# Expert rows laid out by quarter and row, turned by VectorE in 32x32 blocks, with the first four tiles picked by one-hot columns

### Which function is being tuned?

```python
h = modulate(x1, norm2_g, shift2, scale2)        # rms_norm(x1) * (1 + scale2) + shift2
def routed_moe(h, router_w, router_b, w1, w3, w2):
    ...                                          # idx: two experts of one group per token, w: their weights
    gate = jnp.sum(jax.nn.one_hot(idx, N_EXPERTS, dtype=F32) * w[..., None], axis=1).astype(h.dtype)
    out = jnp.zeros_like(h)
    for e in range(N_EXPERTS):
        he = jax.nn.silu(h @ w1[e]) * (h @ w3[e])
        out = out + gate[:, e:e + 1] * (he @ w2[e])
    return out
x2 = x1 + gate2 * routed_moe(h, ...)             # then the final rms_norm
```

### Which lines change?

A row of `slots` is now laid so that a tile arrives with partition = quarter of the row times 32 plus the row. ScalarE copies it (`xq`), VectorE turns it in 32x32 blocks into a middle tile and scales it (`scale_x`), and shifts it into `XT` once the `up` before is through (`shift_x`). The 16 matmuls of `turn_x` are gone. `pick_x(n)` picks the rows of one of the first four tiles with the one-hot marks as stationary operand; tiles 2 and 3 are picked behind `up(0)`. A batch is loaded by four DMAs, one for each quarter, and the first loaded batch is the third one. The zeroing of `ysb` and two writes of zeros to `slots` are gone.

```diff
@@ TensorE
-            psX = open_(pe, ("X",), 1, 2, 3)
+            psX = [open_(pe, ("X", 0), 1, 2, 3), open_(pe, ("X", 1), 1, 4, 5), warm, open_(pe, ("X", 3), 1, 7, 8)]
...
-            def pick_x():
+            def pick_x(n):
                 pe.wait_ge(S_("x1_normed"), TL)
-                pe.wait_ge(S_("marked"), 1)
-                by_tile = psX[:, :].rearrange("p (n i r q) -> p n i r q", n=2, i=DQ // P, q=NQ)
-                for k in range(KD):
-                    for t in range(TL):
-                        ins = mmul(by_tile[:, :, k % 2, :, k // 2], yo[:, t, k * P:(k + 1) * P],
-                                   marks[:, t, :].rearrange("p (n r) -> p n r", n=2),
-                                   start=(k == 0 and t == 0), stop=(k == KD - 1 and t == TL - 1))
-                ins.then_inc(S_("x_turned"), 1)
-
-            def turn_x():
-                for i in range(DQ // P):
-                    for c in range(NQ):
-                        ins = mmul(psX[c * R:(c + 1) * R, i * P:(i + 1) * P],
-                                                  xq[:, i * P + c * R:i * P + (c + 1) * R], ident, start=True, stop=True)
-                ins.then_inc(S_("x_turned"), 1)
+                pe.wait_ge(S_("marked"), 1 + n // 2)
+                for t in range(TL):
+                    for q in range(NQ):
+                        ins = mmul(psX[n][q * R:(q + 1) * R, 0:DQ], marks[:, t, n * R:(n + 1) * R],
+                                   yo[:, t, q * DQ:(q + 1) * DQ], start=(t == 0), stop=(t == TL - 1))
+                ins.then_inc(S_("x_picked"), 1)
@@ up
-                                   XT[:, k % 2, k // 2, :], by_q[:, :, k, q, :], start=(k == 0), stop=(k == KD - 1))
+                                   XT[:, k, :], by_q[:, :, k, q, :], start=(k == 0), stop=(k == KD - 1))
                 ins.then_inc(S_("u_full"), 1)
-                if isinstance(j, int) and j == 0:
-                    pe.sem_inc(S_("x_turned"), 1)
-                    return
-                pe.wait_ge(S_("xq_ready"), j + 2)
-                pe.sem_inc(S_("pe_passed"), 1)
-                turn_x()
...
-            pick_x()
+            pick_x(0)
+            pick_x(1)
             pe.wait_ge(S_("tiles_known"), 1)
             hi = bound(1, 2)
             pe.wait_ge(S_("w_in0"), 48)
             up(0, 0)
+            pick_x(2)
+            pick_x(3)
@@ ScalarE
+            def picked_row(j):
+                act.wait_ge(S_("x_picked"), j + 1)
+                if j:
+                    act.wait_ge(S_("x_turned"), j)
+                run(xq, bank(("warm",) if j == 2 else ("X", j))[:, 0:DQ], ACT.Copy).then_inc(S_("xq_ready"), 1)
+
+            def x_row(j):
+                act.wait_ge(S_("x_turned"), PICKED - 1 + j)
+                act.wait_ge(S_("xrow_in"), ((j + 1) // BATCH) * (16 * NQ))
+                run(xq, xrow[:, bass.ds(((PICKED - 1 + j) & (AHEAD * BATCH - 1)) * DQ, DQ)], ACT.Copy).then_inc(S_("xq_ready"), 1)
...
             with act.Fori(1, n) as j:
                 act.wait_ge(S_("he_ready"), j)
                 gate(j)
-                act.wait_ge(S_("x_turned"), j + 2)
-                x_row(j + 2)
+                x_row(j)
@@ VectorE
-            v.tensor_tensor(marks, share[:, 0, :].unsqueeze(2).to_broadcast(n_places),
-                            places.unsqueeze(1).to_broadcast(n_places), ALU.is_equal).then_inc(S_("marked"), 1)
-            dve.wait_ge(S_("marked"), 1)
+            v.tensor_tensor(marks[:, :, 0:half], chosen(0), places_of(0), ALU.is_equal).then_inc(S_("marked"), 1)
+            v.tensor_tensor(marks_too, chosen(1), places_of(1), ALU.is_equal)
+            step(v.tensor_tensor(marks[:, :, half:2 * half], chosen(0), places_of(1), ALU.is_equal))
+            v.tensor_tensor(marks[:, :, half:2 * half], marks[:, :, half:2 * half], marks_too, ALU.add).then_inc(S_("marked"), 1)
+            dve.wait_ge(S_("marked"), 2)
...
-            v.memset(ysb, 0.0).then_inc(S_("y_ready"), 1)
+            dve.sem_inc(S_("y_ready"), 1)
...
-            def modulate_x(n):
-                dve.wait_ge(S_("x_turned"), n)
-                at = DQ if isinstance(n, int) and n == 1 else 0
-                v.tensor_tensor(XT, psX[:, at:at + DQ].rearrange("p (i r q) -> p i q r", q=NQ, r=R), A2, ALU.mult).then_inc(S_("x_scaled"), 1)
-                dve.wait_ge(S_("x_scaled"), n)
-                v.tensor_tensor(XT, XT, B2, ALU.add).then_inc(S_("x_ready"), 1)
+            def scale_x(j):
+                dve.wait_ge(S_("xq_ready"), j + 1)
+                if not (isinstance(j, int) and j == 0):
+                    dve.wait_ge(S_("x_ready"), j)
+                v.transpose(flat(x_mid), xq).then_inc(S_("x_turned"), 1)
+                dve.wait_ge(S_("x_turned"), j + 1)
+                v.tensor_tensor(x_mid, x_mid, by_row(modP[:, 0, :]), ALU.mult).then_inc(S_("x_scaled"), 1)
+
+            def shift_x(j):
+                if not (isinstance(j, int) and j == 0):
+                    dve.wait_ge(S_("u_full"), j)
+                dve.wait_ge(S_("x_scaled"), j + 1)
+                v.tensor_tensor(XT, x_mid, by_row(modP[:, 1, :]), ALU.add).then_inc(S_("x_ready"), 1)
...
+            scale_x(0)
+            shift_x(0)
+            scale_x(1)
             step(v.tensor_tensor(ra, oh, both(score), ALU.mult))
...
-            with dve.Fori(1, n) as j:
+            def tile(j, before=None):
+                shift_x(j + 1)
                 dve.wait_ge(S_("heT_ready"), j)
                 hidden(j)
-                modulate_x(j + 2)
                 dve.wait_ge(S_("down_full"), j)
                 turn_h(j)
-                out_rows(j)
+                out_rows(j, before)
+                scale_x(j + 2)
+
+            for j in range(1, RING + 1):
+                tile(j)
+            with dve.Fori(1, n - RING) as i:
+                tile(i + RING, i)
@@ GpSimd
             def load_x(b):
-                pool.dma_start(part(xrow, b, AHEAD).rearrange("p (i c) -> p i c", c=DQ),
-                               rows(b).rearrange("(i r) (q c) -> (r q) i c", i=BATCH, c=DQ)).then_inc(S_("xrow_in"), 16)
+                for q in range(NQ):
+                    pool.dma_start(part(xrow, b, AHEAD)[q * R:(q + 1) * R, :].rearrange("r (i c) -> r i c", c=DQ),
+                                   rows(b)[:, q * DQ:(q + 1) * DQ].rearrange("(i r) c -> r i c", i=BATCH)).then_inc(S_("xrow_in"), 16)
...
-            pool.wait_ge(S_("x_turned"), 1)
-            for b in range(1, AHEAD):
...
+            pool.wait_ge(S_("tiles_known"), 1)
+            pool.wait_ge(S_("x_picked"), PICKED)
+            first = PICKED // BATCH
+            for b in range(first, AHEAD):
...
-            pool.wait_ge(S_("y_ready"), 1)
-            for i in range(2):
-                if i:
-                    pool.wait_ge(S_("y_sent"), 16 * NQ)
-                send_y(XTILES // BATCH - 2 + i)
```

More of the change, by code:

```diff
@@ L60 @@
 AHEAD = 4
+PICKED = 4
 XTILES = 2 * T // ROWS_A_TILE + 2 * NE + 4 * BATCH
@@ L294, in build @@
         g2q = alloc(DQ)
-        XT = alloc(DQ // P, NQ, ROWS_A_TILE)
+        XT = alloc(KD, ROWS_A_TILE)
+        x_mid = alloc(KD, ROWS_A_TILE)
         assert top[0] <= phase_base
@@ L321, in build @@
         junk2 = alloc(D)
+        marks = junk2[:, 0:TL * PICKED * ROWS_A_TILE].rearrange("p (t s) -> p t s", t=TL)
         seat_of = alloc(NE)
@@ L324, in build @@
         order_i = alloc(NE).bitcast(I32)
-        pair = [view(top[0] - D - 3 * NE + n * NE * NE, (NE, NE)) for n in range(2)]
+        pair = [view(top[0] - D - 3 * NE + (2 + n) * NE * NE, (NE, NE)) for n in range(2)]
         xrow = yo.rearrange("p t d -> p (t d)")[:, 0:AHEAD * BATCH * DQ]
@@ L330, in build @@
         heT = alloc(NQ, ROWS_A_TILE)
-        marks = xq.rearrange("p (t s) -> p t s", t=TL)
-        places = heT.rearrange("p q r -> p (q r)")[:, 0:2 * ROWS_A_TILE]
+        marks_too = x_mid.rearrange("p k r -> p (k r)").rearrange("p (t s) -> p t s", t=TL)
+        places = heT.rearrange("p q r -> p (q r)")[:, 0:PICKED * ROWS_A_TILE]
         ysb = alloc(RING * DQ)
@@ L1825, in _ @@
             for t in range(TL):
-                run(yo[:, t, :].rearrange("p (k c) -> p k c", k=KD), xr[:, t, :].rearrange("p (c k) -> p k c", k=KD), ACT.Copy,
+                run(yo[:, t, :].rearrange("p (q k c) -> p q k c", q=NQ, k=KD), xr[:, t, :].rearrange("p (q c k) -> p q k c", q=NQ, k=KD), ACT.Copy,
                     scale=small[:, 24 + t:25 + t]).then_inc(S_("x1_normed"), 1)
-            act.wait_ge(S_("tiles_known"), 1)
-            n = act.value_load(first_tile_i[0:1, NE:NE + 1], min_val=1, max_val=XTILES - 4)
+            def picked_row(j):
[3 more added lines that the diff above has]
+                run(xq, bank(("warm",) if j == 2 else ("X", j))[:, 0:DQ], ACT.Copy).then_inc(S_("xq_ready"), 1)
             def x_row(j):
-                act.wait_ge(S_("xrow_in"), (j // BATCH) * 16)
-                run(xq, xrow[:, bass.ds((j & (AHEAD * BATCH - 1)) * DQ, DQ)], ACT.Copy).then_inc(S_("xq_ready"), 1)
```

(106 more changed lines are left out.)

### What did one profiled run look like?

How to read it: one execution, slowest core, us unless ns; L and a number is a source line. 1 busy time by engine, 2 the same in 40 slices (tenths; PEclk the granted TensorE clock), 3 DMA queues, 4 the chain that set the end, 5 groups by cost and what they waited for, 6 DMA issues and landing times.

```text
span 1615.9 us, 26870 instructions
## 1 busy us (share of the span) xinstructions
PE 1525.9 (94%) x10572; PEld 1092.3 (68%) x10573; DVE 903.3 (56%) x1538; ACT 387.8 (24%) x692; POOL 313.5 (19%) x317
## 2 busy tenths in 40 slices
PE   5999999999999899999999999999999989999992
PEld 2567567567567688888755557888875577777761
DVE  2456857847848889862277775565063143333324
ACT  4342522522422410000233235201110121111111
POOL 0205506506506600000000000000000023222222
PEclk9999999999999999999999999999999969999996
DMA  9803312302302367311111011224365168989984
GB/s 342 313 30 79 89 43 53 102 29 53 113 19 77 125 241 250 115 55 53 60 45 53 0 53 52 105 76 151 113 252 208 71 267 335 406 363 424 423 362 169
DMA packets 78046, 249.17 MB, mean 154 GB/s; under 512 B 8049, under 2 KB 17526, under 8 KB 71826
## 3 DMA queue, kind: packets, MB, share of 16 engines
q1 hardware_dynamic: 51984, 180.60, 29.3%
q0 software_dynamic: 14448, 49.49, 8.4%
q10 hardware_dynamic: 11538, 18.03, 4.2%
HBM read 225.94 MB, written 22.16 MB: 154 GB/s over the span
## 4 chain that ended last, share of the span: by engine, by line
PE 81%; DVE 11%; DMA 4%; issue 2%; ACT 1%; POOL 0%; ACTq 0%; DVEq 0%; POOLq 0%
PE psum L588 26%; PE psum L1285 9%; PE psum L520 9%; PE psum L1304 4%; PE psum L524 3%; PE psum L534 3%; PE psum L701 2%; PE psum L1096 2%; PE psum L978 2%; DMA arena<-exp_w_d 2%; PE psum L860 1%; PE psum L835 1%; DVE arena L2399 1%; DVE arena L2177 1%; PE psum L826 1%
## 5 line engine op out<-in xcount | busy, mean ns | idle before, releaser
L588 PE MATMUL psum<-arena 128*128 128x256 f32 x2128 | 472.9, 380 | 6.7 <-DVE arena L2067 3.4
L588 PEld LDWEIGHTS psum<-arena 128*128 128x128 f32 x2128 | 400.2, 190 | 75.3 <-issue 19.6
L1285 PE MATMUL psum<-arena 128*32 128x256 f32 x2816 | 166.9, 386 | 7.4 <-issue 3.4
L1285 PEld LDWEIGHTS psum<-arena 128*32 128x32 f32 x2816 | 113.8, 111 | 51.8 <-issue 15.1
L520 PE MATMUL psum<-arena 128*128 128x512 f32 x320 | 140.5, 592 | 0.0
L520 PEld LDWEIGHTS psum<-arena 128*128 128x128 f32 x320 | 59.2, 189 | 69.6 <-issue 69.3
L1995 DVE SCALAR_TENSOR_TENSOR arena<-arena 128x772 f32<-128x772 f32 (+1 forms) x96 | 101.9, 1062 | 3.4
L2799 DVE TENSOR_TENSOR arena<-arena,psum 128x128 f32<-128x128 f32 x44 | 17.6, 400 | 139.9 <-ACT arena L1839 139.9
L2916 POOL TENSOR_TENSOR arena<-arena 128x512 f32<-128x512 f32 x64 | 89.3, 1402 | 17.0 <-ACT arena L1607 16.8
L1304 PE MATMUL psum<-arena 128*32 128x256 f32 x1408 | 86.0, 379 | 1.4 <-DVE arena L2810 1.2
L2900 POOL TENSOR_TENSOR arena<-arena 128x512 f32<-128x512 f32 x32 | 45.1, 1409 | 217.9 <-ACT arena L1545 217.9
(11 more groups left out here) (416 smaller groups left out, 2212.9 us busy)
## 6 DMA issues: line engine op xcount, KB each, us to landing
arena<-exp_w_d SPq DMA_DIRECT2D x48, 2048.0 KB, 16.8
arena<-w_in_d SPq DMA_DIRECT2D x22, 2048.0 KB, 7.9
arena<-ada_w_d POOLq DMA_DIRECT2D x8, 2048.0 KB, 8.7
slots<-arena POOLq DMA_DIRECT2D x1, 9216.0 KB, 26.9
arena<-ada_w_d SPq DMA_DIRECT2D x4, 2048.0 KB, 20.4
arena<-decay_rows ACTq DMA_DIRECT2D x16, 512.0 KB, 6.8
arena<-ssd_proj_d SPq DMA_DIRECT2D x4, 2048.0 KB, 8.0
arena<-slots POOLq DMA_DIRECT2D x24, 256.0 KB, 9.1
```

What stands on the lines that cost most here:

```text
L588: ins = mmul(bank((name, at))[:, i * 256:(i + 1) * 256], held[:, k, i * P:(i + 1) * P], passed[:, k, :], start=(p in (1, 5, 6) and i == 0 ...
L1285: ins = mmul(psU[q * R:(q + 1) * R, 0:2 * HF].rearrange("r (w n) -> r w n", w=2), XT[:, k % 2, k // 2, :], by_q[:, :, k, q, :], start=(k = ...
```

### How fast was the old version?

| what | value |
| --- | --- |
| time, median of 3 runs | 1616.58 us (1614.7 to 1617.01) |
| time of the profiled execution | 1617.55 us |
| span of its profile | 1615.9 us |
| busy: PE, DVE, ACT, POOL | 94%, 56%, 24%, 19% of the span |
| granted TensorE clock, mean of the span | 0.978 |
| chain that ended last | PE 81%, DVE 11%, DMA 4% |
| `up`, L1285, matmuls | 2816, that is 44 tiles of 64 |
| mean of a 128x128 turn by VectorE (L2805) late in the tiles | 0.31 us |
| last matmul of the tiles ends | 1585.9 us after the span's start |

### What was expected?

It took TensorE's gapless matmuls and the weight stream near 420 GB/s as bounds; about 15 us from the stream plus some 2 to 3 us from the last expert's tiles gave 17 us: 1599.5 us, between 1591 and 1608 us.

### What happened to the run time?

Run time went up by 0.85%.

The changed kernel takes 1629.2 us (median of 5 runs, 1626.33 to 1633.52) where the kernel before takes 1616.58 us: a ratio of 1.0085, 95% interval 1.0062 to 1.0107. It became slower, and 1599.5 us had been predicted. The profiled execution took 1626.33 us, its span is 1624.7 us.

What follows compares the result with a forecast made beforehand.

Steps and rivals of the forecast that it cites:

- near 420 GB/s: Rate of the weight stream, already making TensorE lose some 2 us between 1540 and 1560 us.
- start about 9 us earlier: Stream of the last 13 experts' weights, which starts at 1341.47 us in the kernel before, would start about 9 us earlier.
- its slack: Only some 6 us in the weight stream, most between 1440 and 1460 us; TensorE eats it up, then waits for weights.
- The way to a slower kernel that it named: Four loads hold up GpSimd's queue, results leave late, VectorE stretches tiles by 0.7 us: near 1619 us; slower by over 0.2%: 0.04.
- The 0.44 us of turning a tile's rows on TensorE: Turn before down goes away in 43 of 44 tiles, 0.44 us each, so 19 us on TensorE.
- VectorE's turn, scaling and shifting: In the tiles, turn and scaling of about 1.3 us a tile fit beside matmuls of over 5 us.
- The first `up`: At the start, VectorE's queue decides: it starts near 1312.8 instead of 1321.97 us.
- the weights do cap the gain: TensorE alone would gain about 27 us; the weights allow less, in sum 17 us.
- Picking: At the start, 13.88 us of picking and turning before the first up fall to about 1.6 us for a tile.
- VectorE's terms as stated: Before the first up: routing ends at 1309.5 us, three mark operations add 1.5 us, turning, scaling and shifting 1.4 us.
- 2 to 3 us of the last expert's shorter tiles: At the end, the last expert's tiles behind its weights are shorter, gaining some 2 to 3 us.

### Why was the prediction wrong?

**The main cause.** The change loads a batch of rows by four DMAs, each written to 32 neighbouring partitions. Such loads slow every transfer that runs beside them: at a DMA share of 1.01 the core moved 387 instead of 424 GB/s between 1460 and 1500 us. With the split put alone into the kernel before, that kernel went from 1619.22 to 1640.01 us; with the split taken out of the changed kernel, by one load over all 128 partitions, it took 1603.6 us instead of 1629.2 us. So the split costs some 21 to 26 us, more than all else in the change gives. Two readings of the traces tie the loss to these loads. In the records of the weights' packets (16 KB each, 1355 to 1545 us) the median is 0.61 us in the first 4 us after a batch's loads are issued, 0.76 to 0.82 us from 4 to 9 us after, and 0.61 us again from 10 us on; with the loads on every fourth partition it stays at 0.62 us or less throughout. And the results are sent by four DMAs that each read 32 neighbouring partitions, in the kernel before too, at 424 GB/s: there it is no harm, so what harms are the loads, which write.

**The step that failed.** The prediction took the weight stream to run on "near 420 GB/s", start about 9 us earlier and lose only its slack. It counted the four loads as GpSimd's time alone, and put them at nothing on the DMA engines, without a reason. The stream, from the issue of the loop's first weight load to the end of its last packet, did start 12.5 us earlier (1328.98 instead of 1341.47 us); but it then took 251.9 instead of 227.7 us, 24.2 us longer, and so ended 11.7 us later than before. The last matmul of the tiles ended 9.7 us later. With one load over all partitions the stream took 226.6 us.

**The way to a slower kernel that it named** was half right. It was that four loads to a batch hold up GpSimd's queue, results leave late and VectorE, which waits for them, stretches a tile by 0.7 us over the turn it saved, to 1619 us; that sum comes out only with 0.7 less 0.44 us a tile (43 tiles, less 9 us at the start). Results do leave late, and VectorE does wait for them (48.3 us in 14 waits between 1340 and 1590 us; TensorE's waits for VectorE before `down` add up to 13.2 us there). But the number of loads in GpSimd's queue is not the reason: with four loads on every fourth partition it has as many to issue, and the kernel took 1606.49 us. The transfers themselves were late: a send landed in 7.8 us (median), in 6.6 us with the spread loads, and in 6.3 us before the change. Waits for weights, 13.7 us in three, came on top.

**What held.** The 0.44 us of turning a tile's rows on TensorE are gone from each tile: undisturbed tiles take 5.18 us. VectorE's turn, scaling and shifting fit beside the matmuls. The first `up` began at 1313.04 us, forecast near 1312.8. And the weights do cap the gain: with one load over all partitions the kernel took 1603.6 us, a gain of 16 us where 17 us had been forecast, with 9.7 us of waits for weights left at 422 GB/s.

**What came out right by luck.** Picking was forecast at 1.6 us a tile and took 3.3 us (6.53 us for two); in the changed kernel TensorE's picking, and not VectorE's queue, was the last thing before the first `up`, and VectorE's terms as stated (1309.5, 1.5 and 1.4) add up to 1312.4 and not 1312.8 us. The 17 us were to be 9 us of an earlier start, 6 us of slack eaten and 2 to 3 us of the last expert's shorter tiles. With one load over all partitions the stream started 12.7 us earlier and was 1.1 us shorter, and from its end to the last matmul it took 17.2 us where it took 16.7 us before: 13.4 us in place of 17 us up to the last matmul in these two traces, and from other terms than forecast.

**What came on top.** After a long wait TensorE's matmuls ran slower: the `up` that followed 7.75 us of waiting took 6.43 us instead of 3.66 us, and the granted clock from 1563 to 1569 us was 0.54, near the lower of the clock's two levels (1.2 of 2.4 GHz). Three `up` of the changed kernel were so slowed (6.46, 6.34 and 6.43 us), 2.7 to 2.8 us each. The prediction had no term for it. It isn't what sets the changed kernel apart: the kernel before had two such `up` at its start (6.33 and 5.35 us), and the kernel with one load over all partitions two after waits for weights (6.00 and 6.47 us).

**What it is about the 32 partitions.** Loads on every second partition of one half, no neighbours, were as slow (1628.05 us, 388 GB/s) as those on 32 neighbours, and loads on every fourth of all 128 were not (1606.49 us, 423 GB/s). That a load stays in one half fits all of them; every fourth partition of one half was not run, so the wider spacing is not ruled out. The Trainium skill, SBUF — State Buffer, "Door 1: The DMA port swizzle", says that partitions 0 to 63 reach no more than the 8 of 16 ports that partitions 0 to 31 reach; the four runs agree with that. That the ports are what slows the weights, whose packets go to all partitions, is argued and not shown: no run here measures a port.

### What carries over to other kernels?

Where the DMA engines are full, a transfer's price is not its bytes: ask which partitions it writes, and spread even a small one over both halves of them. The row loads are a small part of what moves (256 KB for a batch of two tiles, while an expert's weights are 6.3 MB), and their placing alone changed the rate of the whole stream by 9%. A change of layout that is free for the compute engines has to be priced at the transfers that fill it; and a DMA share of 1.0 says that the engines are occupied, so read the GB/s beside it. The changed kernel with one load, or with spread loads, was timed with its rows in an order that the steps behind don't expect: to use either, the layout in `slots` or the turn has to be fitted to it, which no run did.

### What did the runs show of the hardware that was not expected?

- The DMA share stays at 1.01 while the rate falls from 424 GB/s to between 376 and 388 GB/s: the same 51984 packets of the queue that carries the weights take 495.5 instead of 473.5 us on each engine. The loss comes in stretches of some 6 us behind each batch of loads (347 and 353 GB/s), with 419 GB/s between them.
- Four DMAs of 64 KB, each to every fourth partition, reach 423 GB/s in the stream, as one DMA of 256 KB to all 128 does (422 GB/s). The number of partitions of a transfer doesn't decide: it is 32 in the fast and in the slow cases of four loads. Whether they lie in one half fits all runs; spacing by four within one half wasn't run.
- Waits of 5.4 and 7.75 us before an `up` were each followed by one at a little over half speed (6.34 and 6.43 us against 3.66 us), so each of these waits for weights cost nearly 3 us more than its length; a wait of 0.59 us was followed by an `up` of 3.66 us.
